# Branch B's attention scores: one product of 256 columns in place of two accumulated ones of 128

### What does this kernel compute?

```python
CHUNK, HEAD_DIM, B_Q_HEADS, B_KV_HEADS, B_LEFT_CHUNKS = 64, 64, 8, 2, 1

def sliding_window_sink_gqa(q, k, v, sink):
    ...
    qc = q.reshape(b, n, CHUNK, B_KV_HEADS, B_GROUP, d)
    kb = chunk_band(k, B_LEFT_CHUNKS)
    vb = chunk_band(v, B_LEFT_CHUNKS)
    scores = jnp.einsum('bnqhgd,bnshd->bhgnqs', qc, kb, preferred_element_type=jnp.float32) * (d ** -0.5)
    ...
    scores = jnp.where(valid[None, None, None, :, None, :], scores, -jnp.inf)
    ...
    p = jax.nn.softmax(jnp.concatenate([scores, sk], axis=-1), axis=-1)[..., :band].astype(v.dtype)
    out = jnp.einsum('bhgnqs,bnshd->bnqhgd', p, vb)

def reference(x, positions, norm_g, w_in, rel_bias, sinks, w_a_out, w_b_out, w_out, final_g):
    for l in range(DEPTH):
        h = rmsnorm(x, norm_g[l])
        proj = jnp.einsum('bsd,de->bse', h, w_in[l])
        qa, ka, va, za, qb, kb, vb, zb, ga, gb = jnp.split(proj, split_idx, axis=-1)
        ya = chunked_relbias_attention(...)
        ya = jnp.einsum('bse,ed->bsd', ya * jax.nn.silu(za), w_a_out[l])
        qbr, kbr = rope(qb, positions), rope(kb, positions)
        yb = sliding_window_sink_gqa(qbr, kbr, vb, sinks[l])
        yb = jnp.einsum('bse,ed->bsd', yb * jax.nn.silu(zb), w_b_out[l])
        merged = jax.nn.sigmoid(ga) * ya + jax.nn.sigmoid(gb) * yb
        x = x + jnp.einsum('bsd,de->bse', merged, w_out[l])
    return rmsnorm(x, final_g)
```

### What was edited?

Per half of the queries (`c`) there is now one product of 256 columns over both arrangements of the keys instead of two accumulated products of 128. The results of the two arrangements lie side by side in PSUM, and a unit's scores fill a bank of 512 columns. ScalarE copies the second arrangement's result for both halves to the unit's buffer in SBUF, VectorE adds the first arrangement's from PSUM to it, waits for that, and then subtracts the mask and takes the maxima from SBUF instead of from PSUM. Two semaphores (`cross_done`, `sb_done`) are new; the hunk that only declares them is left out here.

```diff
@@ -566,7 +566,7 @@
         def scores_psum(t):
             if t.which == "A":
                 return flat(0)[:, P:P + len(t.keys) * P]
-            return acc[:, t.i % 2, 0:2 * P].rearrange("p (u c) -> p u c", u=2)
+            return acc[:, t.i % 2, :].rearrange("p (c i k) -> p c i k", c=2, i=2)
 
         def head(t):
             return t.l * HEADS + 2 * t.p + t.u
@@ -988,9 +988,8 @@
                 for c in range(2):
                     keys = band_b(t, c)
                     q = qb_st[t.l][kv][:, t.u, 2 * (t.m - QT[t.l][0]) + c, :, :].rearrange("p j q -> p (j q)")
-                    for part in range(2):
-                        mm = pe.matmul(scores_psum(t)[:, c, :], q, kb_st[t.l][:, kv, part, keys.start - k0:keys.stop - k0],
-                                       start=part == 0, stop=part == 1)
+                    mm = pe.matmul(scores_psum(t)[:, c, :, :], q, kb_st[t.l][:, kv, :, keys.start - k0:keys.stop - k0],
+                                   start=True, stop=True)
                 mm.then_inc(qk_done, 1)
 
             def tr(t):
@@ -1309,6 +1308,13 @@
                     act.wait_ge(rt_ps, STAGE_NO[n] - 1)
                     act.activation(rc[1][0][:, :], bank(n)[:, 0:256], ACT.Tanh, scale=0.5).then_inc(z2_tanh, 1)
 
+            def cross_scores(t):
+
+                if t.i >= len(s_buf[t.l]):
+                    act.wait_ge(tr_done, GROUP0[t.g - len(s_buf[t.l]) + 1])
+                act.wait_ge(qk_done, t.g + 1)
+                act.activation(s_pair(t)[:, :, 0:P], scores_psum(t)[:, :, 1, :], copy).then_inc(cross_done, 1)
+
             def exps(t):
                 i = t.g % 8
                 act.wait_ge(mx_done, t.g + 1)
@@ -1344,6 +1350,8 @@
             def steps(l):
                 units = OF_LAYER[l]
                 for s in range(STEP0[l], STEPS[l]):
+                    if FIRST_B[l] <= s < len(units):
+                        cross_scores(units[s])
                     if 0 <= s < len(units):
                         exps(units[s])
                     if l == 1:
@@ -1611,9 +1619,14 @@
                 dve.wait_ge(sk_done, sum(a.which == "B" for a in UNITS[:t.g + 1]))
                 if t.g == OF_LAYER[0][FIRST_B[0]].g:
                     dve.wait_ge(pad_in, 16)
+                n_b = sum(a.which == "B" for a in UNITS[:t.g + 1])
+                both = s_pair(t)[:, :, 0:P]
+                dve.wait_ge(cross_done, n_b)
+                dve.tensor_tensor(both, scores_psum(t)[:, :, 0, :], both, ALU.add).then_inc(sb_done, 1)
+                dve.wait_ge(sb_done, n_b)
                 for c in range(2):
                     s = s_pair(t)[:, c, :]
-                    ins = dve.tensor_tensor_reduce(s[:, 0:P], scores_psum(t)[:, c, :], pad_f[:, band_b(t, c)], -SCALE,
+                    ins = dve.tensor_tensor_reduce(s[:, 0:P], s[:, 0:P], pad_f[:, band_b(t, c)], -SCALE,
                                                    s[:, P:P + 1], ALU.add, ALU.min, nmax[:, i, c:c + 1])
                 ins.then_inc(mx_done, 1)
 
```

More of the change, by code:

```diff
@@ L451, in build @@
          xs_done, ht_ps, ht_hi, ht_lo, pj_done, pj_hi, pj_out, rope_m, rope_o, rt_ps, vb_hi, z2_tanh, z2_out, g2_out,
-         qk_done, sk_done, mx_done, ex_done, ri_done, pr_done, tr_done, ph_done, pl_done, av_done, y_half, y_mid, y_done,
+         qk_done, cross_done, sb_done, sk_done, mx_done, ex_done, ri_done, pr_done, tr_done, ph_done, pl_done, av_done, y_half, y_mid, y_done,
          zy_done, yg_h, yg_l, g_done, sig_done, yo_done, mm_done, mt_ps, mg_h, mg_l, o_done, x_new, fin_y) = [
@@ L457, in build @@
                  "xs_done ht_ps ht_hi ht_lo pj_done pj_hi pj_out rope_m rope_o rt_ps vb_hi z2_tanh z2_out g2_out "
-                 "qk_done sk_done mx_done ex_done ri_done pr_done tr_done ph_done pl_done av_done y_half y_mid y_done "
+                 "qk_done cross_done sb_done sk_done mx_done ex_done ri_done pr_done tr_done ph_done pl_done av_done y_half y_mid y_done "
                  "zy_done yg_h yg_l g_done sig_done yo_done mm_done mt_ps mg_h mg_l o_done x_new fin_y").split()]
```

### What does the profiler show before the change?

The page is one execution under the profiler, slowest core; times in us unless marked ns, Lnnn a source line. Parts: engine busy times, 40 slices in busy tenths (PEclk is TensorE's granted clock), DMA queues, the critical chain, the costliest instruction groups (busy, mean ns, idle before and its releaser), DMA issues.

```text
span 743.8 us, 12425 instructions; the slowest of 8 cores (741.4 to 743.8 us)
## 1 busy us (share of the span) xinstructions
PE 725.0 (97%) x4794; PEld 691.0 (93%) x4794; DVE 379.0 (51%) x935; ACT 282.8 (38%) x679; POOL 356.0 (48%) x311
## 2 busy tenths in 40 slices
PE   7899999999999999999999999999999999999996
PEld 6898999999999999999999999999888899988885
DVE  5774776666778886677411011112156235573422
ACT  5624675655655554445101011011313223443202
POOL 2215876755777357868644541661791016331000
PEclk9999999999999999999999999999999999999999
DMA  8324324310302231122222130323634036496760
GB/s 250 122 78 122 118 70 113 105 47 19 103 14 89 68 115 58 57 63 81 59 84 85 58 86 21 121 85 108 233 114 145 5 96 213 165 311 223 269 229 30
DMA packets 26076, 82.32 MB, mean 111 GB/s; under 512 B 3969, under 2 KB 4737, under 8 KB 26018
## 3 DMA queue, kind: packets, MB, share of 16 engines
q1 hardware_dynamic: 26018, 81.52, 34.1%
HBM read 79.76 MB, written 5.82 MB: 115 GB/s over the span
## 4 chain that ended last, share of the span: by engine, by line
PE 86%; DVE 8%; ACT 3%; issue 2%; DMA 1%; DVEq 0%; SPq 0%; ACTq 0%
PE acc L892 21%; PE acc L894 20%; PE acc L893 20%; PE acc L937 7%; PE acc L1017 3%; PE acc L1004 3%; PE acc L1196 2%; PE acc L1185 2%; PE acc L979 2%; PE acc L980 2%; DVE xt L1505 1%; PE acc L992 1%; PE acc L905 1%; DVE pt L1636 1%; PE acc L1024 1%
## 5 line engine op out<-in xcount | busy, mean ns | idle before, releaser
L892 PE MATMUL acc<-hTb,w_hi 128*128 128x320 f32 x576 | 178.9, 311 | 1.0 <-DVE k L1533 1.0
L893 PE MATMUL acc<-hTb,w_hi 128*128 128x320 f32 x576 | 178.0, 309 | 0.0
L894 PE MATMUL acc<-hTb,w_lo 128*128 128x320 f32 x576 | 178.0, 309 | 0.0
L793 POOL TENSOR_TENSOR w_lo<-w_raw,w_hi 128x1024 fp32r<-128x1024 f32 x60 | 148.9, 2482 | 16.1 <-ACT w_hi L1228 11.8
L787 POOL TENSOR_SCALAR w_hi<-w_raw 128x1024 fp32r<-128x1024 f32 x52 | 57.1, 1097 | 146.2 <-DMA w_raw<-weights 130.5
L892 PEld LDWEIGHTS acc<-hTb,w_hi 128*128 128x128 f32 x576 | 108.2, 188 | 1.3 <-issue 1.3
L893 PEld LDWEIGHTS acc<-hTb,w_hi 128*128 128x128 f32 x576 | 108.2, 188 | 0.0
L894 PEld LDWEIGHTS acc<-hTb,w_lo 128*128 128x128 f32 x576 | 108.1, 188 | 0.0
L892 PE MATMUL acc<-w_hi,hTb 128*128 128x256 f32 (+1 forms) x248 | 75.9, 306 | 0.1
L825 POOL TENSOR_TENSOR bm<-bias,pad_f 128x640 f32<-128x640 f32 (+1 forms) x48 | 74.9, 1562 | 0.9
L894 PE MATMUL acc<-w_hi,hTb 128*128 128x256 f32 (+1 forms) x248 | 74.5, 300 | 0.0
(11 more groups left out here) (218 smaller groups left out, 1552.7 us busy)
## 6 DMA issues: line engine op xcount, KB each, us to landing
w_raw<-weights SPq DMA_DIRECT2D x94, 512.0 KB, 4.9
wy_raw<-weights SPq DMA_DIRECT2D x12, 512.0 KB, 6.5
bias<-bias_dram SPq DMA_DIRECT2D x16, 320.0 KB, 4.4
xt<-x SPq DMA_DIRECT2D x8, 512.0 KB, 11.4
wo_raw<-weights SPq DMA_DIRECT2D x6, 512.0 KB, 8.4
bias_dram<-ext_dram SPq DMA_DIRECT2D x1, 2560.0 KB
xr<-x SPq DMA_DIRECT2D x5, 512.0 KB, 9.2
wx_raw<-weights SPq DMA_DIRECT2D x4, 512.0 KB, 8.9
```

The lines of the kernel that those rows point to most:

```text
L793: pool.tensor_tensor(lo, raw, hi.bitcast(F32), ALU.subtract).then_inc(lo_pool, 1)
L892: pe.matmul(dst, stat[0], mov[0], start=first, stop=False)
L893: pe.matmul(dst, stat[0], mov[1], start=False, stop=False)
L894: return pe.matmul(dst, stat[1], mov[0], start=False, stop=last)
```

### How long did it take before?

| | before |
|---|---|
| time, median of 3 runs | 746.07 us (745.32 to 746.7) |
| the profiled execution | 745.67 us, span of its slowest core 743.8 us |
| spans of the 8 cores | 741.4 to 743.8 us |
| granted TensorE clock | 0.997 to 0.999 of full speed |
| TensorE products, busy | 725.0 us (97%), 4,794 |
| TensorE weight loads, busy | 691.0 us (93%) |
| VectorE, busy | 379.0 us (51%) |
| ScalarE, busy | 282.8 us (38%) |
| GpSimd, busy | 356.0 us (48%) |
| chain that ended last | TensorE 86%, VectorE 8%, ScalarE 3% |

### What did the forecast say?

TensorE's nearly always busy stream of products was taken to set branch B's end. Saving 3.8 us less 1.5 us given back makes 2.3 us, so 743.8 us from 746.07, between 741.6 and 746.4.

### Faster or slower?

New time over old: 1.0302, so slower.

| | before | changed |
|---|---|---|
| time, median of 8 runs | 746.06 us | 768.25 us |
| ratio | 1 | 1.0302 (95% interval 1.029 to 1.0313) |
| span of the slowest core, profiled | 743.8 us | 766.8 us |
| granted TensorE clock of the cores | 0.997 to 0.999 | 0.987 to 0.993 |
| TensorE products | 4,794 | 4,746 |

The account below looks back on a forecast made before the run.

Parts of the forecast that it names:

- The added time was to be absorbed in most steps: Branch B, most steps of 3.9 us: maxima about 0.55 us later, absorbed by VectorE's idle 0.75 us before its subtraction.
- The saving of the products: Branch B's scores on TensorE: 0.40 us per unit becomes about 0.24; 3.8 us in all, 3.2 in layer 0.
- What the chain gives back: TensorE's longer waits at branch B's query rotations, 0.5 and 0.7 us, and at its end, 0.3 us: 1.5 us.
- three waits that already existed: TensorE's waits for its rotated tile, 0.67 and 0.32 us, and for VectorE's last additions at branch B's end, 0.76 us.
- The other side that was named: Hop ScalarE to VectorE makes VectorE some 0.8 us late in a dozen steps, TensorE waits: 749 us; slower: 0.12.

### Why was the prediction wrong?

**Main cause: the new place of an operand, not any added work.** The change moved the first operand of VectorE's maxima from PSUM to SBUF, where the mask already lay. With both operands in SBUF, a maxima instruction of 128x128 that takes 0.34 us takes up to 2.59 us when GpSimd is splitting weights (reading SBUF) beside it: ten times in layer 0. Over all 48 maxima VectorE was busy 21.2 us longer. TensorE then idled 21.70 us in the stretch of branch B in layer 0 instead of 1.75 and the kernel took 768.25 us instead of 746.06. With the sum written back to PSUM and read there, and everything else kept, it took 750.7 us; with the kernel before changed only so that its scores were copied to SBUF and read there, 767.0 us; with GpSimd's subtractions in that stretch replaced by writes that read nothing, 746.4 us (one run). So about 18 of the 22 us are this collision. The Trainium skill (SBUF — State Buffer, section "Who interferes with whom") states it: a VectorE instruction with two SBUF inputs contends with a GpSimd instruction that reads SBUF, and not with one that only writes it. The traces agree on both counts: 2.50 us under a subtraction, 0.34 us inside a memset.

**The step that failed.** The prediction priced the added instructions and took the moved one as unchanged: it counted a copy, an addition and a wait, and gave the maxima their old duration, 344 ns on average; in the changed kernel they took 786 ns. That their source had moved stands in one line of the diff and in one sentence of the description. The trace of the kernel before held the price. It has another VectorE instruction with both operands in SBUF, the product of `yb` and `z_act`, which took 0.81 us where GpSimd wasn't splitting weights. Timeline of VectorE, then of GpSimd, in the kernel before:

```profile
330.41 1.62 DVE L1655 TENSOR_TENSOR yb<-yb,z_act 128x640 f32<-128x640 f32 x1
351.51 0.81 DVE L1655 TENSOR_TENSOR yb<-yb,z_act 128x640 f32<-128x640 f32 x1
```

```profile
330.30 1.05 POOL L787 TENSOR_SCALAR w_hi<-w_raw 128x1024 fp32r<-128x1024 f32 x1
331.44 2.85 POOL L793 TENSOR_TENSOR w_lo<-w_raw,w_hi 128x1024 fp32r<-128x1024 f32 x1
```

At 330.41 us it takes twice its time, and GpSimd's subtraction behind it takes 2.85 us instead of 2.41. In the same trace the maxima, with PSUM as their source, keep 0.34 us in the middle of such a subtraction:

```profile
283.33 0.34 DVE L1616 CUSTOM_DVE_ANT_0 s<-acc,pad_f,s 128x128 f32<-128x128 f32 x1
```

```profile
282.84 2.41 POOL L793 TENSOR_TENSOR w_lo<-w_raw,w_hi 128x1024 fp32r<-128x1024 f32 x1
```

**The added time was to be absorbed in most steps: less of it was, even without the hold-ups.** The prediction took VectorE's idle time of 0.75 us in one step of 3.9 us as room for about 0.55 us more. With the hold-ups removed (the sum in PSUM), TensorE waited six times for VectorE to free the bank of the values' products. With them, up to 2.25 us more for one instruction, the delay reached TensorE through the values' products (ten waits for VectorE's `yb`, 13.4 us) and the turned queries (6.9 us).

**The saving of the products: right in the stream, too high in time.** Forecast were 0.24 us instead of 0.40 us for a unit's scores and 3.8 us in all. The starts came 0.24 us apart as forecast, and TensorE's busy time in layer 0 fell by 3.5 us where 3.2 were forecast. But with the products alone the kernel took 744.4 us and saved 2.4 us: TensorE idled 1.3 us more in the stretch of branch B in layer 0, waiting for VectorE, whose own work had hardly become shorter.

**What the chain gives back: mis-sized by a factor of four.** 1.5 us were forecast. Without the collision the copy and the addition together cost 6.3 us over the products alone, and the change would still have been slower than before (750.7 against 746.7 us). The addition is most of it: over the products alone, the addition without the copy (748.6 us) cost 4.3 us, and the copy with the wait for it, without the addition (745.9 us), 1.3 us, which isn't clear of the noise. The chain was priced at three waits that already existed, but it made new ones: with the sum in PSUM TensorE waited six times for `yb`, 2.9 us in all, and 4.0 us for the turned queries, against 0.8 and 1.0 us before.

**The other side that was named** had VectorE late by 0.8 us in a dozen steps, 749 us. Waits of that kind are what the kernel with the sum in PSUM shows, in eight places and not a dozen, and it took 750.7 us; they weren't the larger part.

**A cost that no one counted.** After its long idle stretches TensorE ran at the lower of its two clock levels (1.2 in place of 2.4 GHz) for a while: behind 4.91 us of idling, products of 320 columns came 0.27 us apart instead of 0.15. The granted clock was 0.50 behind that wait and twice more in the stretch of branch B. Its average there was 0.96 (1.00 before), which over 117.19 us is some 5 us of full clock (an estimate from the rounded share; part of it fell on idle time). The same products (645 and 646 in the records) kept TensorE busy 95.49 us there against 88.74 us with the products alone. So the loss is part idle time, part slow products behind it.

### What carries over to other kernels?

When a change moves an operand of VectorE from PSUM to SBUF, look at the other operand and at GpSimd: two SBUF operands beside a GpSimd instruction that reads SBUF are paid with the rest of that instruction, here up to 2.25 us on one of 0.34 us. Writing the intermediate sum back to PSUM took 0.43 us where writing it to SBUF took 0.42 us, and with the maxima reading it there the kernel was about 18 us faster. And where TensorE already waits for VectorE, don't take added VectorE work as absorbed: the 20 additions in the layer where TensorE waits, of 0.43 us each, cost the kernel about half of their own time, 4.3 us, and that is more than the 2.4 us that the products saved.

### What did the runs show of the hardware?

- GpSimd's instruction with one input (`w_hi<-w_raw`, 1.05 us) holds a VectorE instruction with two SBUF inputs up as well as the one with two inputs; the memset (0.95 us) doesn't.
- A maxima instruction that was held up ends 0.14 to 0.15 us behind the end of the GpSimd instruction in its way. Between two GpSimd instructions in a row one waiting maxima instruction slipped through, and the next one waited again (0.73 and 2.56 us).
- The hold-up runs both ways: GpSimd's subtraction took 2.85 us instead of 2.41 behind a VectorE instruction with two SBUF inputs. So such collisions were there before the change too.
